# Hybrid decoder layer on eight cores: where Down's results wait for the last normalisation

### What does this kernel compute?

```python
x = x + _rmsnorm(merged @ w_out, g_post_mix)
h2 = _rmsnorm(x, g_pre_ffn)
f = (silu(h2 @ w_gate) * (h2 @ w_up)) @ w_down            # "Down"; w_down is 5632 x 2048
x = x + _rmsnorm(f, g_post_ffn)
x = x + sigmoid(x @ w_ple_gate) * (p @ w_ple)             # embedding input p has width 256
```

### What was edited?

Down's results of chunks 0 and 1 and tiles 12 to 15 of chunk 2 are copied to places in SBUF whose contents are no longer read (`fh`), and stay there. Tiles 0 to 11 of chunk 2 still go to DRAM, and come back in five pieces (`FBACK`): three ahead of or between the loads of `x2c` of chunks 0 and 1, two that wait for residuals 11 and 14 of chunk 1. SyncE issues the four loads of chunk 2's `x2c` behind those. `x2T` becomes one tile per chunk, and the sigmoid's buffers are taken from others that are then free.

```diff
--- before.py
+++ after.py
@@ -128,6 +128,8 @@
 PL_SEQ = [(b, c) for c in range(3) for b in range(6)] + [(b, c) for b in range(6, 16) for c in range(3)]
 PL_POST = (1, 2, 1, 2, 2, 1, 2, 2, 1, 2)
 DN_POST = ((), (0, 1, 2, 3, 4), (5, 6, 7, 8, 9, 10), (11, 12, 13, 14, 15))
+DN_KEPT = 12
+FBACK = ((0, 2), (2, 3), (3, 5), (5, 9), (9, 12))
 
 
 DN_LAST = [DN_SEQ.index((15, c)) for c in range(3)]
@@ -192,7 +194,7 @@
         L.nS = dout("nS", [4, 128, 32])
         L.mS = dout("mS", [4, NSEQ])
         L.x1s = nc.dram_tensor("x1s", [3, 128, 16 * 368], F32).ap()
-        L.fsc = nc.dram_tensor("fsc", [3, 128, 16 * 368], F32).ap()
+        L.fsc = nc.dram_tensor("fsc", [128, DN_KEPT * 368], F32).ap()
 
         A = L.A = Arena(big, SBUF_BYTES)
         B = Bump(A, 0, SBUF_BYTES)
@@ -348,21 +350,30 @@
         assert a_cs + 8192 + UNIT <= wd_at[0]
         L.wdt = [A.view(a, [128, 44, 128], BF16) for a in wd_at]
 
-        L.x2T = A.view(o_R1 - 2 * 16 * (HALO + T), [128, 16, T], BF16)
+        a_h = o_R1 - 2 * 16 * (HALO + T)
+        L.x2T = [A.view(a_h + 32 * CH[c][0], [128, 16, CH[c][1]], BF16) for c in range(3)]
         un_at = [a_s + i * UNIT for i in range((a_wo - a_s) // UNIT)] \
             + [wd_at[3] + 11264 + i * UNIT for i in range((wd_at[0] - wd_at[3] - 11264) // UNIT)]
         assert len(un_at) >= 15, len(un_at)
         dun = [unit(a) for a in un_at[0:15]]
         L.fst, L.acc3, L.sq3, L.rs3 = dun[7:10], dun[10:13], dun[13:15], dun[6]
-        L.fr5 = [A.view(a_s + i * 2 * UNIT, [128, 736], F32) for i in range(3)]
+        late = [ac_at[k] + 64 * CH[k][1] for k in range(2)]
+        assert late[0] + 5 * UNIT <= ac_at[0] + 88 * CH[0][1] and late[1] + 6 * UNIT <= ac_at[1] + 88 * CH[1][1]
+        assert late[0] >= ac_at[0] + 44 * CH[0][1] and a_h + 23552 + 8 * UNIT <= o_R1
+        f_at = [[a_h + b * 1408 for b in range(16)],
+                [a_h + 23552 + b * UNIT for b in range(8)] + [a_s + k * UNIT for k in range(4)]
+                + [late[0] + k * UNIT for k in range(4)],
+                [a_s + 4 * UNIT, a_s + 5 * UNIT, late[0] + 4 * UNIT, late[1] + 4 * UNIT, late[1] + 5 * UNIT]
+                + [a_s + k * UNIT for k in range(4)] + [late[0] + k * UNIT for k in range(3)] + [late[1] + k * UNIT for k in range(4)]]
+        L.fh = [[A.view(a, [128, CH[c][1]], F32) for a in f_at[c]] for c in range(3)]
+        L.fback = [A.view(f_at[2][b0], [128, (b1 - b0) * CH[2][1]], F32) for b0, b1 in FBACK]
         L.x2c = [A.view(ac_at[c], [128, 16, CH[c][1]], F32) for c in range(3)]
         wpt_at = [wd_at[i] + k * 4608 for i in range(3) for k in range(2)]
         L.wpt = [A.view(a, [128, 18, 128], BF16) for a in wpt_at]
         L.pTt = [A.view(wd_at[i] + 9216, [128, 2, 368], BF16) for i in range(3)]
         ey = ac_at[2] + 16 * 368 * 4
         L.yb = [unit(ey + i * UNIT) for i in range(6)]
-        ey = ac_at[1] + 16 * 368 * 4
-        L.sg = [unit(ey + i * UNIT) for i in range(4)]
+        L.sg = dun[13:15] + dun[7:9]
 
     def bank(L, i, n=512):
         return L.ps[:, i * 512: i * 512 + n]
@@ -956,7 +967,7 @@
         for kc in range(16):
             if b == 0:
                 pe.wait_ge(*at("down_act", "x2T", c, kc))
-            ins = pe.matmul(pg, w[:, kc, :], L.x2T[:, kc, t0:t0 + n], start=kc == 0, stop=kc == 15)
+            ins = pe.matmul(pg, w[:, kc, :], L.x2T[c][:, kc, :], start=kc == 0, stop=kc == 15)
         ins.then_inc(*up("ple_pe", it))
         if it == 1:
             norm3(2)
@@ -1316,9 +1327,8 @@
         act.activation(dst, dst, AF.Exp, scale=-0.5).then_inc(*up("down_act", "rs3", c))
 
     def features(c, b):
-        t0, n = CH[c]
         act.wait_ge(*at("down_dve", "x2", c, b))
-        act.copy(L.x2T[:, b, t0:t0 + n], L.x2c[c][:, b, :]).then_inc(*up("down_act", "x2T", c, b))
+        act.copy(L.x2T[c][:, b, :], L.x2c[c][:, b, :]).then_inc(*up("down_act", "x2T", c, b))
 
     for it, (b, c) in enumerate(DN_SEQ):
         n = CH[c][1]
@@ -1334,12 +1344,15 @@
             if it >= 5:
                 act.wait_ge(*at("down_dve", "acc", it - 2))
             act.activation(L.sq3[it % 2][:, 0:n], pb, AF.Square).then_inc(*up("down_act", "sq", it))
-        f_ = L.fst[it % 3][:, 0:n]
-        if it >= 3:
-            act.wait_ge(*at("fst%d" % (it % 3), it - 3))
-        act.copy(f_, pb).then_inc(*up("down_act", "f", it))
-        act.wait_ge(*at("down_act", "f", it))
-        act.dma_start(out=L.fsc[c][:, b * n:(b + 1) * n], in_=f_).then_inc(*landed("fst%d" % (it % 3), it))
+        if c < 2 or b >= DN_KEPT:
+            act.copy(L.fh[c][b], pb).then_inc(*up("down_act", "f", it))
+        else:
+            f_ = L.fst[b % 3][:, 0:n]
+            if b >= 3:
+                act.wait_ge(*at("fst%d" % (b % 3), b - 3))
+            act.copy(f_, pb).then_inc(*up("down_act", "f", it))
+            act.wait_ge(*at("down_act", "f", it))
+            act.dma_start(out=L.fsc[:, b * n:(b + 1) * n], in_=f_).then_inc(*landed("fst%d" % (b % 3), b))
         if c > 0:
             if b == 12:
                 rsqrt3(c - 1)
@@ -1353,6 +1366,10 @@
         act.wait_ge(*at("ple_pe", it))
         if it >= 4:
             act.wait_ge(*at("ple_dve", "y", it - 4))
+        elif it < 2:
+            act.wait_ge(*at("down_dve", "acc", 47))
+        else:
+            act.wait_ge(*at("fst%d" % (it - 2), it + 7))
         act.activation(L.sg[it % 4][:, 0:n], bank((it % 3) * 2, n), AF.Sigmoid).then_inc(*up("ple_act", it))
         if it == 1:
             rsqrt3(2)
@@ -1933,11 +1950,15 @@
 
     def residual3(c, b):
         n = CH[c][1]
-        f_, x_ = L.fr5[(b // 2) % 3][:, (b % 2) * n:(b % 2 + 1) * n], L.x2c[c][:, b, :]
+        f_, x_ = L.fh[c][b], L.x2c[c][:, b, :]
         if b == 0:
             dve.wait_ge(*at("down_act", "rs3", c))
-        if b % 2 == 0:
-            dve.wait_ge(*at("fr%d" % ((b // 2) % 3), c, b // 2))
+        if c == 2 and b < DN_KEPT:
+            for k, (b0, b1) in enumerate(FBACK):
+                if b == b0:
+                    dve.wait_ge(*at("fback%d" % k))
+        else:
+            dve.wait_ge(*at("down_act", "f", DN_SEQ.index((b, c))))
         if b % 4 == 0:
             dve.wait_ge(*at("x2c%d" % (b // 4), c))
         dve.scalar_tensor_tensor(f_, f_, L.g3T[:, b:b + 1], L.rs3[:, 0:n], ALU.mult, ALU.mult).then_inc(*up("down_dve", "f", c, b))
@@ -2330,45 +2351,40 @@
             side.tick()
     side.rest()
 
-    def f_load(c, q):
-        n = CH[c][1]
-        if q >= 3:
-            sp.wait_ge(*at("down_dve", "x2", c, 2 * (q - 3) + 1))
-        elif c > 0:
-            sp.wait_ge(*at("down_dve", "x2", c - 1, 2 * (6 + q if q < 2 else 5) + 1))
-        for b in (2 * q, 2 * q + 1):
-            it = DN_SEQ.index((b, c))
-            sp.wait_ge(*at("fst%d" % (it % 3), it))
-        sp.dma_start(out=L.fr5[q % 3][:, 0:2 * n], in_=L.fsc[c][:, 2 * q * n:(2 * q + 2) * n]).then_inc(*landed("fr%d" % (q % 3), c, q))
+    def f_back(k):
+        b0, b1 = FBACK[k]
+        n = CH[2][1]
+        for b in range(b0, b1):
+            sp.wait_ge(*at("fst%d" % (b % 3), b))
+        if k == 0:
+            sp.wait_ge(*at("Cs2", "out", 62))
+        if k == 3:
+            sp.wait_ge(*at("down_dve", "x2", 1, 11))
+        if k == 4:
+            sp.wait_ge(*at("down_dve", "x2", 1, 14))
+        sp.dma_start(out=L.fback[k], in_=L.fsc[:, b0 * n:b1 * n]).then_inc(*landed("fback%d" % k))
 
     def x2_loads(c):
         n = CH[c][1]
         sp.wait_ge(*at("down_pe", "f", DN_SEQ.index((15, c))))
-        if c == 0:
-            sp.wait_ge(*at("Cs2", "out", 62))
         for q in range(4):
             for k in (2 * q, 2 * q + 1):
                 sp.wait_ge(*at("x1s%d" % ((c * 8 + k) % 3), c, k))
+            if c > 0:
+                sp.wait_ge(*at("down_dve", "x2", c - 1, 4 * q))
             sp.dma_start(out=flat(L.x2c[c][:, 4 * q:4 * q + 4, :]), in_=L.x1s[c][:, 4 * q * n:(4 * q + 4) * n]).then_inc(
                 *landed("x2c%d" % q, c))
-            if q < 3:
-                f_load(c, q)
-
-    for it, (b, c) in enumerate(DN_SEQ):
-        if b >= 12 and c > 0:
-            for k in DN_POST[b - 12]:
-                if k % 2 == 1 and k // 2 + 3 < 8:
-                    f_load(c - 1, k // 2 + 3)
-        if b == 15:
-            x2_loads(c)
-    todo = iter(range(16))
+
+    f_back(0)
+    x2_loads(0)
+    f_back(1)
+    x2_loads(1)
+    f_back(2)
+    f_back(3)
+    f_back(4)
+    x2_loads(2)
     for it, (b, c) in enumerate(PL_SEQ):
         n = CH[c][1]
-        if 2 <= it < 12:
-            for _ in range(PL_POST[it - 2]):
-                k = next(todo)
-                if k % 2 == 1 and k // 2 + 3 < 8:
-                    f_load(2, k // 2 + 3)
         sp.wait_ge(*at("ple_dve", "y", it))
         sp.dma_start(out=L.y_out[c * 16 + b][:, 0:n], in_=L.yb[it % 6][:, 0:n]).then_inc(*landed("y%d" % (it % 6), it))
 
```

### What does the profiler show before the change?

The page is one execution under the profiler, slowest core; times in us unless marked ns, Lnnn a source line. Parts: engine busy times, 40 slices in busy tenths (PEclk is TensorE's granted clock), DMA queues, the critical chain, the costliest instruction groups (busy, mean ns, idle before and its releaser), DMA issues.

```text
span 2533.2 us, 45695 instructions; the slowest of 8 cores (2518.9 to 2533.2 us)
## 1 busy us (share of the span) xinstructions
PE 2408.1 (95%) x18175; PEld 1488.2 (59%) x18175; DVE 894.9 (35%) x1758; ACT 514.4 (20%) x925; POOL 231.3 (9%) x407
## 2 busy tenths in 40 slices
PE   5899999999899999999988999999999999999699
PEld 4655885596454444445654665565556566666355
DVE  2452125314563111111356444444444410003453
ACT  5221024203422111111444100000001011112321
POOL 1010014322530000000000000000000000000000
PEclk9999999999999999999998999999999999999899
DMA  9122612791593244543364777777778654445973
GB/s 239 70 59 48 109 36 35 116 152 29 90 156 73 59 99 81 101 88 73 90 168 133 147 182 175 176 182 183 176 175 188 167 113 96 98 96 153 241 164 88
DMA packets 112130, 310.46 MB, mean 123 GB/s; under 512 B 10994, under 2 KB 48882, under 8 KB 98546
## 3 DMA queue, kind: packets, MB, share of 16 engines
q0 software_dynamic: 40144, 163.66, 37.5%
q1 hardware_dynamic: 60386, 126.04, 15.4%
q10 hardware_dynamic: 11392, 17.83, 1.9%
HBM read 407.63 MB, written 63.50 MB: 186 GB/s over the span
## 4 chain that ended last, share of the span: by engine, by line
PE 84%; DMA 5%; DVE 5%; issue 2%; ACT 2%; POOL 0%; DVEq 0%; SPq 0%; ACTq 0%; POOLq 0%
PE ps L907 24%; PE ps L936 11%; PE ps L641 5%; PE ps L819 5%; PE ps L831 5%; PE ps L824 5%; PE ps L688 4%; PE ps L959 3%; PE ps L869 3%; PE ps L516 2%; PE ps L836 2%; PE ps L489 2%; PE ps L401 2%; PE ps L625 2%; DMA big<-fsc 2%
## 5 line engine op out<-in xcount | busy, mean ns | idle before, releaser
L907 PE MATMUL ps<-big 128*128 128x368 bf16 (+1 forms) x4224 | 663.9, 318 | 7.8 <-ACT big L1265 7.8
L907 PEld LDWEIGHTS ps<-big 128*128 128x128 bf16 x4224 | 408.8, 98 | 266.9 <-issue 39.1
L936 PE MATMUL ps<-big 128*128 128x368 bf16 (+1 forms) x2112 | 324.9, 317 | 0.0
L936 PEld LDWEIGHTS ps<-big 128*128 128x128 bf16 x2112 | 206.7, 98 | 118.2 <-issue 0.4
L1305 ACT ACTIVATE big<-big 128x352 f32<-128x352 f32 (+1 forms) x132 | 66.6, 504 | 576.8 <-DVE big L1904 576.7
L1906 DVE TENSOR_TENSOR big<-ps,big 128x352 f32<-128x352 f32 (+1 forms) x132 | 70.6, 535 | 226.7 <-PE ps L907 226.7
L641 PE MATMUL ps<-big 128*128 128x128 bf16 (+1 forms) x2304 | 134.1, 219 | 0.7 <-issue 0.7
L959 PE MATMUL ps<-big 128*128 128x368 bf16 (+1 forms) x768 | 130.1, 323 | 2.9 <-ACT big L1321 2.9
L1784 DVE TENSOR_TENSOR big<-big,ps 128x512 f32<-128x512 f32 (+1 forms) x48 | 25.5, 532 | 303.4 <-PE ps L831 303.4
L641 PEld LDWEIGHTS ps<-big 128*128 128x128 bf16 (+1 forms) x2304 | 129.8, 99 | 2.9 <-issue 0.9
L869 PE MATMUL ps<-big 128*128 128x368 bf16 (+1 forms) x768 | 120.6, 320 | 7.6 <-ACT big L1294 7.6
(11 more groups left out here) (296 smaller groups left out, 2552.9 us busy)
## 6 DMA issues: line engine op xcount, KB each, us to landing
big<-wgu_t POOLq DMA_DIRECT2D x44, 1024.0 KB, 9.7
big<-sC SPq DMA_DIRECT2D x64, 512.0 KB, 5.0
CS<-big SPq DMA_DIRECT2D x64, 512.0 KB, 5.7
big<-wmg_t POOLq DMA_DIRECT2D x16, 1792.0 KB, 11.4
big<-wdn_t POOLq DMA_DIRECT2D x16, 1408.0 KB, 10.3
big<-x SPq DMA_DIRECT2D x16, 1024.0 KB, 11.7
big<-sC POOLq DMA_DIRECT2D x64, 256.0 KB, 6.6
big<-wpg_t POOLq DMA_DIRECT2D x16, 576.0 KB, 9.7
```

The source lines that it names most:

```text
L907: ins = pe.matmul(bank(bb + half, n), w[:, 16 * half + kc, :], L.h2T[:, kc, t0:t0 + n], start=kc == 0, stop=kc == 15)
L936: ins = pe.matmul(bank(it % 6, n), L.wdt[b % 4][:, kc, :], L.actc[c][:, kc, :], start=kc == 0, stop=kc == 43)
```

### How long did it take before?

| | |
|---|---|
| time, median of 3 runs | 2534.07 us |
| profiled execution | 2534.71 us |
| its span on the slowest core (7) | 2533.2 us |
| spans of the eight cores | 2518.9 to 2533.2 us |
| TensorE busy in matmuls | 2408.1 us, 95% of the span |
| VectorE, ScalarE busy | 894.9 us (35%), 514.4 us (20%) |
| TensorE busy in 2310 to 2360 us | 50.00 of 50 us, granted clock 1.00 |
| TensorE busy in 2370 to 2380 us | 0.00 of 10 us, clock 0.63, DMA engines' share 1.05 |
| TensorE busy in 2380 to 2390 us | 3.04 of 10 us, clock 0.51 |
| TensorE busy in 2390 to 2400 us | 6.24 of 10 us, clock 0.83 |
| DRAM scratch to SBUF (`fsc`) in the chain that ended last | 2% of the span |

### Did it help?

Faster: a run takes 0.64% less time than it did.

| | before | after |
|---|---|---|
| time, median | 2534.07 us (3 runs, 2531.23 to 2534.25) | 2516.59 us (4 runs, 2516.53 to 2518.32) |
| ratio | | 0.9936, 95% interval 0.9917 to 0.9956 |
| profiled execution | 2534.71 us | 2516.54 us |
| span of its slowest core | 2533.2 us (core 7) | 2514.9 us (core 3) |
| HBM read, written by that core | 407.63, 63.50 MB | 400.98, 56.85 MB |

Some executions, of 2610.72 to 2854.87 us, had the cores of a die at a lower granted clock and are left out of all times here (with one of 2850.62 us counted, the median before would be 2534.16 us); one of 2542.86 us in the fourth experiment, with cores 0 to 3 at 0.971 to 0.980 and the others at 0.985 to 0.988, is counted and widens that experiment's interval.

A forecast was written before the change was run, and what follows sets the result against it. Chunk 1's residuals, waiting on DRAM reads, were taken to hold up the first sigmoid and what follows, with TensorE alone setting the end after chunk 2's last copy. 2534 - 21.4 + 1 = 2513.7, forecast 2514 us, range 2504 to 2528.

The forecast's parts named there:

- The sigmoid's gain: ScalarE's first sigmoid, behind chunk 1's last residuals, can start near 2371.7 instead of 2393.11 us: 21.4 us sooner.
- 23.2: End of VectorE's last sum of squares before the embedding: for Down's last tile it is done near 2364.7 us.
- 6.3: Chunk 1's last five residuals need only VectorE, about 1.25 us each with the hand-over, so 6.3 us.
- charged 1 us: Chunk 2's read-back stands ahead of its residual inputs in one queue, some 2 MB before the first residual: 1 us lost.
- The danger that the prediction named: Chunk 2's late reads need 21 and 13 us in turn; first residual near 2404, not 2399; kernel about 2539 us.
- Only the gap counts: At Down to embedding, only TensorE's 18.46 us stand before chunk 2's norm matmul counts; matmuls around it run without one.

The follow-up runs named there:

- the fourth experiment: Changed kernel, but results of chunks 0 and 1 all stored to DRAM and read back as soon as each pair is stored: 2518.50 us, ratio 0.9978 to the kernel before.

### Why was the prediction right, and which steps of it were off?

**The main cause.** Each core works through its tokens in three chunks, 0 to 2; a residual is the pair of VectorE operations that adds one tile of Down's normalised results to the layer's stream. Before, VectorE needed Down's results of chunk 1 back from DRAM just when six weight tiles of the embedding (576 KB each) and the residual inputs were being loaded. The reads of 368 KB then took 13.6 us in the median on core 7, VectorE fell behind, and with it the last sum of squares, the first sigmoid and chunk 2's residuals. With chunk 1 alone sent through DRAM again and the rest of the change kept, the kernel took 2533.24 us and the reads 13.4 us; the kernel before took 2530.88 us beside it (ratio 1.0007, interval 0.9995 to 1.0018). With that read-back left in, but the six weight loads cut to a ninth, it took 2519.46 us, where the kernel before took 2535.76, and the reads 6.2 us.

Reads on SyncE's queue were slowed by loads on GpSimd's, as the traces of these two runs show. The Trainium skill, "DMA: Bandwidth & Descriptors", section "Queues, rings and completion order", states that each DMA engine goes round between the queues that have work for it, a packet at a time. The traces agree in so far as 13.4 us fell to 6.2 us when the other queue was thinned; they do not show the packets' order.

**Where the time was expected.** The prediction said that VectorE, held by the reads of chunk 1, makes the last sum of squares and so the first sigmoid late, and this is the mechanism that the runs show. It forecast 2514 us with a range of 2504 to 2528, and 2516.59 us was measured: 0.64% less than before by the ratio, within 2% as forecast. Distances are given here from a mark, the first matmul of chunk 1's norm, which stands between two Down tiles and waits for nothing, as means of the eight cores unless a core is named. The prediction took the first sigmoid of the embedding as the point from which everything follows at a fixed distance, and in the mean that held: from there to the end it was 190.25 - 49.98 = 140.27 us before and 171.43 - 31.48 = 139.95 us after. On single cores it was 138.3 to 141.4 us. Between the slowest cores of the two profiled executions, 7 before and 3 after, the gain is 20.1 us at the sigmoid, less 1.1 us behind it, less 0.7 us because the mark itself came later: 18.3 us.

**The sigmoid's gain was sized at 21.4 us; it was 18.5.** The prediction put the sigmoid at 2371.7 us instead of 2393.11. On the core that it read, 7, the sigmoid came 51.61 us behind the mark before, and on the changed kernel's cores it comes 31.48 us behind it, 20.1 us sooner. The missing 1.3 us lie in VectorE's queue: VectorE was assumed idle when Down's last tile ended, but it was then in the six residuals ahead of the last sum of squares (2358.57 to 2365.62 us), and that sum ended 25.1 us behind the mark (2367.29 - 2342.20), and not 23.2. The five residuals behind it took 5.8 us more, not 6.3. The other 1.6 us are the choice of the core: 7 had the latest sigmoid of all, 51.61 us against 49.98 in the mean.

**The late read-back of chunk 2 was charged 1 us.** In the slowest core's trace the first residual of chunk 2 came 8.26 us behind the sigmoid, where the slowest core before has 6.25: 2.0 us; in the mean of the cores 0.7 (6.99 against 6.26). With chunk 2's tiles sent through DRAM late, as before, the residual came 6.33 us behind the sigmoid. At the end 1.1 us of the 2.0 were left between those two cores and none in the mean, so that the charge of 1 us comes so near is partly luck. The danger that the prediction named, these reads taking 21 and 13 us one behind the other, did not come about: the two late pieces of 736 and 552 KB landed in 7.9 and 6.6 us.

**"Only the gap counts" was wrong as a reason.** The prediction pointed to TensorE's 18.46 us of standing before chunk 2's norm matmul. That was the figure of one core. On core 5 of the kernel before the same gap was 8.26 us:

```profile
2378.60 1.57 PE L925 MATMUL ps<-big 128*128 128x368 f32 x2 [8.26 <-DVE big L1956]
```

Yet its first sigmoid came 51.25 us behind the mark and its end 191.30, against 51.61 and 191.70 on core 7: TensorE stood elsewhere instead, 4.4 us before the embedding's first tile and 5.4 us behind the norm matmul, where core 7 stood 0 and 3.8 us. On these two cores the end goes with the time at which VectorE and ScalarE are through with chunk 1, and not with the one gap. The sum was right because it was built on the sigmoid's start.

**Two of the change's three parts carry little.** With chunk 0 through DRAM again the kernel took 2517.14 us (ratio to the kernel before 0.9946, the changed kernel's 0.9936), and the 2.8 us that the stretch lost came through later residual inputs; chunk 0's reads, issued before the weights, took 4.7 us and made VectorE wait 0.5 us. With chunk 2 through DRAM late it took 2515.47 us (0.994). Chunk 1 kept on chip alone was not run. Nor are the bytes of Down's results the cause: with chunks 0 and 1 both stored and read back, but as soon as they are stored, the sigmoid was at 31.48 us, as in the changed kernel, and the stretch 2.8 us longer (174.19 us). That the loss came from *when* the reads were made, and beside what, is shown by this run and the one with thin weights together. How much of it the three pairs of buffers caused by themselves was not separated further than the 173.11 - 171.43 = 1.7 us which remained with thin weights.

### What carries over to other kernels?

Before keeping a result on chip to save its way through DRAM, look at what else the DMA engines carry at the moment it comes back: here reads of 352 KB ahead of the next stage's weights made VectorE wait 0.5 us (2.8 us of the stretch), reads of 368 KB beside them cost the kernel some 19 us, and reading back earlier, where there is room, was worth all but 2.8 us of what not moving the results was. Judge a stage by the distance between two marks that all cores have, and by the chain that gates the next stage, not by the longest gap of the busiest engine on one core.

### What was not expected of the hardware?

- TensorE's clock fell behind a short stand too. After the 3.99 us of waiting that are left in the changed kernel (core 3), two matmuls took 0.46 us, then 16 took 4.23 us where the next 16 took 2.55. The granted clock was 1.00 in 2374 to 2376 us, 0.50 (its lower level, 1.2 GHz, where the upper one is 2.4) in 2378 to 2380 us, and 1.00 in 2382 to 2384 us. That wait costs more than its own length.
- It did not fall on every core. On core 5 the same stand, of 3.98 us, was followed by no slow matmuls. The last stands before chunk 2's residuals are through, of 2.1 and 0.7 to 0.8 us, are on every core of both kernels: the 16 matmuls of the next embedding tile took 2.66 us on core 2 before and on cores 1 and 4 after, and 3.57 to 5.11 us on the others. These three cores went from the sigmoid to the end in 138.3 to 138.4 us, the others in 139.8 to 141.4. What decides it is not shown.
- The cores of the two profiled executions reached the mark between 2330.0 and 2342.2 us although the cores of one execution run the same instructions, but from the mark to Down's end all sixteen took 21.34 or 21.35 us. Differences between the cores arise before the stretch, and hide gains of some us in it from a total time.
